# Product-key experts: gathered rows per token, or a dense pass over both tables

### What does this kernel compute?

```python
def peer_ffn(h, w_q, key1, key2, u_tab, v_tab):      # u_tab, v_tab: 16384 x 1024
    # per chunk of 128 tokens
    q = (xc @ w_q).reshape(128, 8, 256)
    s1 = q[..., :128] . key1 ; s2 = q[..., 128:] . key2      # 128 sub-keys each
    v1, i1 = lax.top_k(s1, 16) ; v2, i2 = lax.top_k(s2, 16)
    vs, ci = lax.top_k(all 256 sums v1 + v2, 16)
    expert = i1[ci // 16] * 128 + i2[ci % 16]
    g = softmax(vs)
    act = gelu(einsum('td,thkd->thk', xc, u_tab[expert]))
    return einsum('thk,thkd->td', g * act, v_tab[expert])
```

### What was edited?

The indirect transfers, the dot products and the diagonal matrices are gone. Each layer now treats both chunks (256 tokens) at once. The expert index is split into a first half e1 (128 values, "cells") and a second half e2 (on the partitions). The u table is streamed once per layer in 64 tiles of 1 MB (two cells each, stored transposed); TensorE forms the product of every expert with every token, and ScalarE writes its Gelu to the SBUF array `cells` [e2, e1, token] (128 KB per partition). For each group of four tokens VectorE makes one-hot rows of e1 and e2 for the 128 slots, ScalarE scales those of e2 by the gates, and TensorE multiplies the two, which gives a dense 128x128 matrix of gates per token; VectorE multiplies it into `cells` for pairs that are already there and copies it for the others, which GpSimd multiplies with the activations when they come. The v table is then streamed once in 64 tiles, and TensorE multiplies `cells` with it into four PSUM banks. Weights of the mixers, which had a ring of their own, lie in `cells` while it is not in use; the ring has 4 buffers of 1 MB and the modulation of the shift and scale is applied as columns while the transposed norm is copied. The host stores all weights in tiles contiguous per partition.

```diff
-RING = 9
-GS = 2
-GG = SLOTS // GS
-WR = 5
+PAIRS = NKEY // 2
+GT = 4
+GROUPS_C = P // GT
+RING = 4
+TAIL = 2
+BEFORE = 15
+WITH_0 = 14
+BETWEEN = 22
...
+    def experts(layer, last_mods, next_mods):
+        steps = []
+        for b in range(BLOCKS + 1):
+            if b < BLOCKS:
+                steps.append(("query", layer, b))
+            if b:
+                steps.append(("key", layer, b - 1))
+                if b % 2 == 0:
+                    steps.append(("route", layer, 0, b // 2 - 1))
...
+        steps += spread(acts(BEFORE), last_mods, 2, 2)
+        steps += [("gate", layer, 0), ("slotT", layer, 0)]
+        steps += mixes(0, WITH_0)
+        steps += [("route", layer, 1, h) for h in range(PH)] + acts(BETWEEN)
+        steps += [("gate", layer, 1), ("slotT", layer, 1)]
+        steps += mixes(1, PAIRS - p)
+        steps += spread([("val", layer, q) for q in range(PAIRS - TAIL)], next_mods, 6, 6)
+        return steps + [("tail", layer, c) for c in range(CHUNKS)] + [("finish", layer, c) for c in range(CHUNKS)]
...
# GpSimd
-                    nc.gpsimd.indirect_dma_start(
-                        out=ring[:, n % RING, :], out_offset=None, in_=a[f"uv{layer}"],
-                        in_offset=bass.IndirectOffsetOnAxis(ap=ids[:, v % 2, j:j + 1], axis=0),
-                    ).then_inc(row_in[n % RING], 16)
+            def act_(layer, p):
...
+                pair = cells[:, 2 * p:2 * p + 2, 0:k]
+                nc.gpsimd.tensor_tensor(pair, pair, gtmp[:, p % 2, :, 0:k], ALU.mult).then_inc(paired, 1)
...
# TensorE
-                for s, half in slots:
-                    j = n * GS + s
-                    last = nc.tensor.matmul(acc[half][:, :], diag[:, n % 2, s, :],
-                                            ring[:, j % RING, D + half * NT:D + (half + 1) * NT], ...)
+            def mix(layer, g):
+                pe.wait_ge(hot_ready, nth["hot", layer, g] + 1)
+                bank = open_bank("mix", layer, g)
+                for j in range(GT):
+                    last = nc.tensor.matmul(bank[:, j * NKEY:(j + 1) * NKEY], hot[:, g % 2, 1, j, :],
+                                            hot[:, g % 2, 0, j, :], start=True, stop=True)
+                last.then_inc(full_of("mix", layer, g), 1)
+
+            def act_(layer, p):
...
+                for e in range(2):
+                    for k in range(KC):
+                        last = nc.tensor.matmul(bank[:, e * T:(e + 1) * T], u[:, e, k, :], hT[:, k, :],
+                                                start=k == 0, stop=k == KC - 1)
+                last.then_inc(full_of("act", layer, p), 1)
...
+            def values(layer, p, c, half, e):
+                r = entry["val", layer, p]
+                return nc.tensor.matmul(bank_of("acc", layer, c, half)[:, :], cells[:, 2 * p + e, c * P:(c + 1) * P],
+                                        ring[:, r % RING, e * D + half * NT:e * D + (half + 1) * NT],
+                                        start=p == 0 and e == 0, stop=p == PAIRS - 1 and e == 1)
...
# ScalarE
-                nc.scalar.activation(gel[:, n % 2, :], dots[:, n % 2, :], ACT.Gelu).then_inc(gelued, 1)
+            def hot_(layer, g):
+                c, t = divmod(GT * g, P)
+                act.wait_ge(hot_raw, nth["hot", layer, g] + 1)
+                for j in range(GT):
+                    last = nc.scalar.activation(hot[:, g % 2, 1, j, :], hot[:, g % 2, 1, j, :], ACT.Copy,
+                                                scale=eT[:, c, 2, t + j:t + j + 1])
+                last.then_inc(hot_ready, 1)
+
+            def act_(layer, p):
...
+                if k < T:
+                    last = nc.scalar.activation(cells[:, 2 * p:2 * p + 2, k:T], pair[:, :, k:T], ACT.Gelu)
+                if k:
+                    if n >= 2:
+                        act.wait_ge(paired, n - 1)
+                    last = nc.scalar.activation(gtmp[:, p % 2, :, 0:k], pair[:, :, 0:k], ACT.Gelu)
+                last.then_inc(free_of("act", layer, p), 1)
...
# VectorE
-                    last = nc.vector.tensor_tensor_reduce(
-                        out=ring[:, j % RING, 0:D], in0=ring[:, j % RING, 0:D], in1=h2[:, v % CHUNKS, :], scale=1.0,
-                        scalar=0.0, op0=ALU.mult, op1=ALU.add, accum_out=dots[:, n % 2, s:s + 1])
+            def hot_(layer, g):
...
+                if g >= 2:
+                    wait_full(dve, "mix", layer, g - 2)
+                nc.vector.tensor_tensor(
+                    hot[:, g % 2, :, :, :], iota[:, :].unsqueeze(1).unsqueeze(1).to_broadcast([P, 2, GT, NKEY]),
+                    eT[:, c, 0:2, t:t + GT].unsqueeze(3).to_broadcast([P, 2, GT, NKEY]), ALU.is_equal)\
+                    .then_inc(hot_raw, 1)
+
+            def mix(layer, g):
+                n = pairs_before[layer, g]
+                t = GT * g
+                wait_read(dve, "act", layer, n - 1)
+                wait_read(dve, "act", layer, n - 2)
+                wait_full(dve, "mix", layer, g)
+                gates = bank_of("mix", layer, g)[:, :].rearrange("p (t e) -> p e t", t=GT)
+                here = cells[:, 0:2 * n, t:t + GT]
+                last = nc.vector.tensor_tensor(here, here, gates[:, 0:2 * n, :], ALU.mult)
+                if n < PAIRS:
+                    last = nc.vector.tensor_copy(cells[:, 2 * n:NKEY, t:t + GT], gates[:, 2 * n:NKEY, :])
+                last.then_inc(free_of("mix", layer, g), 1)
```

More of the change, by code:

```diff
@@ L35 @@
 SLOTS = PH * PK
[L36 to L41, removed]
-RING = 9
-GS = 2
-GG = SLOTS // GS
-WR = 5
+PAIRS = NKEY // 2
[6 more added lines that the diff above has]
+BETWEEN = 22
 MOD_TILES = 6 * D // NT
-MIX0_TILES = 4
-MIX1_TILES = 6
+MOD_ROWS = LAYERS * MOD_TILES
 OUT_TILES = D // NT
[L51 to L67, removed]
+IN_TILES = 4
+BLOCKS = 2 * PH
+SCORES = NKEY - BLOCKS
+ROW_PARTS = (2, 5)
+COLUMN_PARTS = {0: 0, 1: 1, 3: 2, 4: 3}
 def trunk(nc, a, out):
@@ L79, in mods, with spread @@
         return steps + [("mod", layer, tiles[-1])]
-    def products(name, v, i):
-        return [(name, v, 2 * i), (name, v, 2 * i + 1), (name + "read", v, i)]
-    def mixer_input(v, tiles):
+    def spread(stages, other, start, step):
         steps = []
[L86 to L151, removed]
@@ L155, in trunk @@
[L155 to L209, removed]
@@ L212, in trunk, with transposed, attention @@
-    through = [2 * max(used[key] for key in load if load[key] == t) + 2 for t in range(len(source))]
-    nth, first_batch, counts, batches = {}, {}, {}, 0
+        other = list(other)
+        for n, s in enumerate(stages):
+            steps.append(s)
+            if n >= start and (n - start) % step == 0 and other:
+                steps.append(other.pop(0))
+        return steps + other
+    def transposed(layer, which):
+        return [("normT", layer, which, b) for b in range(4)]
+    def attention():
+        heads = [(c, h) for c in range(CHUNKS) for h in range(HEADS)]
+        steps = [("qkT", 0, 0), ("qkT", 0, 1), ("pool", 0), ("poolout", 0)]
+        for i in range(len(heads) + 2):
+            if i == 4:
+                steps += [("qkT", 1, 0), ("qkT", 1, 1)]
+            if i == 5:
+                steps += [("pool", 1), ("poolout", 1)]
+            if i < len(heads):
+                steps.append(("score", *heads[i]))
+            if 0 <= i - 1 < len(heads):
+                steps.append(("probT", *heads[i - 1]))
+            if i >= 2:
+                steps.append(("value", *heads[i - 2]))
+            if i == HEADS + 1:
+                steps.append(("attout", 0))
+            if i == HEADS + 3:
+                steps.append(("attT", 0))
+            if i == HEADS + 4:
+                steps.append(("out", 0, 0, 0))
+            if i == HEADS + 6:
+                steps.append(("out", 0, 0, 1))
+        return steps + [("attout", 1), ("attT", 1), ("out", 0, 1, 0), ("out", 0, 1, 1)]
@@ new lines, in experts, with acts, mixes @@
+    def experts(layer, last_mods, next_mods):
[7 more added lines that the diff above has]
+                    steps.append(("route", layer, 0, b // 2 - 1))
+        p = 0
+        def acts(n):
+            nonlocal p
+            made = [("act", layer, p + i) for i in range(n)]
+            p += n
+            return made
+        def mixes(c, n):
+            g0 = c * GROUPS_C
+            made = [("hot", layer, g0), ("hot", layer, g0 + 1)]
+            pairs = acts(n)
+            for j in range(GROUPS_C):
+                made.append(("mix", layer, g0 + j))
+                if j + 2 < GROUPS_C:
+                    made.append(("hot", layer, g0 + j + 2))
+                while pairs and (n - len(pairs)) * GROUPS_C < n * (j + 1):
+                    made.append(pairs.pop(0))
+            return made + pairs
+        steps += spread(acts(BEFORE), last_mods, 2, 2)
[6 more added lines that the diff above has]
+        return steps + [("tail", layer, c) for c in range(CHUNKS)] + [("finish", layer, c) for c in range(CHUNKS)]
@@ new lines, in trunk @@
```

(276 more changed lines are left out.)

1018 lines of the change are left out of this document (471 added, 547 removed).

### What does the profiler show before the change?

One profiled execution on the slowest core, in us unless ns is written; L12 is line 12 of the kernel. 1 busy time (PEld: TensorE's weight loads), 2 busy tenths in 40 slices (PEclk: granted clock), 3 DMA queues, 4 the chain that ended last, 5 costly groups with the idle time before them and its releaser, 6 DMA issues.

```text
span 1764.2 us, 12481 instructions
## 1 busy us (share of the span) xinstructions
PE 1435.3 (81%) x3640; PEld 610.3 (35%) x3640; DVE 1181.2 (67%) x3204; ACT 225.3 (13%) x537; POOL 567.5 (32%) x516
## 2 busy tenths in 40 slices
PE   5988898888887776988896779989888776777776
PEld 1433353433332222433342234344333332222222
DVE  2336956799998445446658853659999975666665
ACT  0211140122111000000001100001111200000000
POOL 0001333433333122323333323333333344444442
PEclk8999899999999888999999889999999889999999
DMA  9987989899998999999999889999998989999996
GB/s 363 377 321 263 388 325 367 354 400 394 411 409 305 406 405 408 413 410 413 413 413 418 338 335 411 411 403 399 342 381 333 354 339 422 422 421 421 421 422 274
DMA packets 141064, 671.48 MB, mean 381 GB/s; under 512 B 10668, under 2 KB 11436, under 8 KB 75460
## 3 DMA queue, kind: packets, MB, share of 16 engines
q0 software_dynamic: 73728, 536.90, 75.5%
q1 hardware_dynamic: 66980, 132.73, 20.3%
q10 hardware_dynamic: 288, 1.05, 0.2%
HBM read 669.60 MB, written 1.05 MB: 380 GB/s over the span
## 4 chain that ended last, share of the span: by engine, by line
PE 38%; DVE 28%; DMA 25%; issue 8%; SPq 1%; ACT 1%; POOL 0%; POOLq 0%; DVEq 0%; ACTq 0%
PE p_acc L644 20%; DMA t_ring<-in_uv,t_ids 17%; PE p_g L484 13%; DVE t_ring L1057 7%; DMA t_wring<-in_ada_w 4%; DVE t_diag L1048 3%; DMA t_wring<-in_conv_w_in 3%; DVE t_hm L994 2%; PE p_g L507 2%; PE p_t L492 1%; DVE t_i L993 1%; DMA t_ring<-in_ada_w 1%; DVE t_hm L1020 1%; DVE t_hm L1023 1%; DVE t_sub L1025 1%
## 5 line engine op out<-in xcount | busy, mean ns | idle before, releaser
L644 PE MATMUL p_acc<-t_ring,t_diag 128*128 128x512 f32 x2048 | 994.8, 634 | 239.0 <-DVE t_diag L1048 238.9
L465 POOL DMA_INDIRECT t_ring<-in_uv,t_ids x512 | 567.3, 1108 | 1173.6 <-PE p_acc L644 990.6
L1057 DVE CUSTOM_DVE_ANT_0 t_ring<-t_ring,t_h 128x1024 f32<-128x1024 f32 x512 | 616.4, 1224 | 289.9 <-DMA t_ring<-in_uv,t_ids 286.0
L644 PEld LDWEIGHTS p_acc<-t_ring,t_diag 128*128 128x128 f32 x2048 | 401.3, 202 | 805.4 <-issue 462.8
L484 PE MATMUL p_g<-t_wring,t_hT 128*128 128x512 f32 x480 | 217.2, 597 | 8.3 <-DMA t_wring<-in_conv_w_in 7.5
L817 ACT ACTIVATE t_gel<-t_dots 128x2 f32<-128x2 f32 x256 | 51.9, 203 | 1238.7 <-DVE t_dots L1057 1238.7
L1048 DVE TENSOR_SCALAR t_diag<-t_ident,t_coef 128x128 f32<-128x128 f32 x512 | 123.8, 284 | 21.3 <-PE p_acc L644 12.4
L484 PEld LDWEIGHTS p_g<-t_wring,t_hT 128*128 128x128 f32 x480 | 91.2, 191 | 124.0 <-issue 112.9
L871 DVE SCALAR_TENSOR_TENSOR t_modsum<-t_adab,t_ident,p_g 128x512 f32<-128x512 f32 x24 | 17.9, 747 | 109.8 <-PE p_g L507 109.7
L507 PE MATMUL p_g<-t_wring,t_silu 128*32 128x512 f32 x304 | 46.5, 720 | 40.6 <-DMA t_wring<-in_ada_w 40.5
L484 PE MATMUL p_g<-t_ring,t_hT 128*128 128x512 f32 x96 | 46.1, 641 | 1.4 <-ACT t_hT L700 1.4
(11 more groups left out here) (123 smaller groups left out, 672.2 us busy)
## 6 DMA issues: line engine op xcount, KB each, us to landing
t_wring<-in_ada_w SPq DMA_DIRECT2D x38, 1024.0 KB, 16.1
t_wring<-in_conv_w_in SPq DMA_DIRECT2D x24, 1024.0 KB, 32.5
t_wring<-in_peer_w_q SPq DMA_DIRECT2D x22, 1024.0 KB, 16.3
t_ring<-in_ada_w SPq DMA_DIRECT2D x10, 1024.0 KB, 14.2
t_ring<-in_uv,t_ids POOLq DMA_INDIRECT x512, 10.6
t_wring<-in_conv_w_out SPq DMA_DIRECT2D x8, 1024.0 KB, 33.5
t_ring<-in_ab_w_in SPq DMA_DIRECT2D x6, 1024.0 KB, 14.3
t_wring<-in_ab_w_in SPq DMA_DIRECT2D x4, 1024.0 KB, 12.3
```

What stands on the lines that cost most here:

```text
L465: nc.gpsimd.indirect_dma_start(out=ring[:, n % RING, :], out_offset=None, in_=a[f"uv{layer}"], in_offset=bass.IndirectOffsetOnAxis(ap=ids[ ...
L644: last = nc.tensor.matmul(acc[half][:, :], diag[:, n % 2, s, :], ring[:, j % RING, D + half * NT:D + (half + 1) * NT], start=g == 0 and s ...
L1057: last = nc.vector.tensor_tensor_reduce(out=ring[:, j % RING, 0:D], in0=ring[:, j % RING, 0:D], in1=h2[:, v % CHUNKS, :], scale=1.0, scala ...
```

### What were the times without the change?

| | before |
|---|---|
| median of 3 | 1770.04 us |
| lowest, highest | 1767.73, 1770.85 us |
| span of the profiled execution | 1764.2 us |
| mean granted TensorE clock | 0.941 |
| PE busy | 1435.3 us (81%) |
| DVE busy | 1181.2 us (67%) |
| POOL busy | 567.5 us (32%) |
| ACT busy | 225.3 us (13%) |
| moved by DMA | 671.48 MB, mean 381 GB/s |

### Faster or slower?

New time over old: 1.4621, so slower.

| | before | after |
|---|---|---|
| median | 1768.99 us (4 runs) | 2585.12 us (4 runs) |
| lowest, highest | 1767.73, 1770.85 us | 2580.53, 2595.01 us |
| ratio to before | | 1.4621, 95% interval 1.4583 to 1.4659 |
| span of the profiled execution | 1764.2 us | 2593.2 us |
| mean granted TensorE clock | 0.941 | 0.957 |

The kernel takes 46% longer. It moves 45% fewer bytes and halves VectorE's work, and TensorE's busy time grows by 1,000 us. The page after shows it at a glance: the engines' busy time, the slices of TensorE, and the chain, of which TensorE now holds 92% (38% before).

The account below looks back on a forecast made before the run. Memory traffic was taken to bound the kernel before; the work then moves to TensorE. 150 us to the first query, two layers 1,084, between them 100, end 10: 1,344, plus 36 for the clock, 1,380 us; range 1,300 to 1,490.

Parts of the forecast that it names:

- The step that failed: TensorE's product price: sixteen 128x512 products in 7.03 us, so 0.43 us each, and 0.215 us for 256 columns.
- Both large terms: TensorE work per layer: 1,024 activation (u) products at 220 us and 512 value products at 220 us.
- the gate products of the mix stages: TensorE in the mix stages: eight 128x128 products take 1.04 us; TensorE needs 1.9 us per group of four tokens.
- The first query: Start of the kernel: 150 us to the first query.
- the 36 us added for the clock: Whole kernel: 36 us added to 1,344 for the granted clock, 0.94 and 0.96 in late stretches before.
- The transfers as its bound: Kernel before: memory traffic bounds it, transfer engines 95 to 100% busy from 700 us on, closely followed by TensorE.
- VectorE's and ScalarE's work in a mix stage: Per group of four tokens: VectorE 1.23 us (one-hots) and 0.7 us (product), ScalarE 4 x 0.37 us.
- Columns set the price, as said: TensorE products: cost goes with columns, so 256 columns take 0.215 us.
- The other side: Whole kernel ends slower than before if mix stages run in series; slower by over 0.2% had chance 0.03.
- mix stages in series at 1,980 us: Mix stages not overlapping: 7.2 us per group, 128 groups take 920 us instead of 320, giving 1,980 us.
- The smaller risk: Vector product in the mix stages: strided operands could add 90 us.

### Why was the prediction wrong?

The forecast was 1,380 us, with 0.96 for faster; it took 2585.12 us, 46% more than before. The main cause is the price of a float32 product on TensorE, which was busy for 94% of the new kernel's span. A call is two instructions, each with a matmul row of its own in the profile, and each takes about the time of two bfloat16 products of as many columns (0.216 against 0.113 us for 256 columns): a call costs 0.43 us for 256 columns, 0.86 us for 512. The dense form has 2,048 and 1,024 such calls, 1,761 us of TensorE (2,048 x 0.43 + 1,024 x 0.86), where the gathering form had 1,024 calls of 512 columns, 880 us. With these products alone read as bfloat16, at 0.26 of the price, the kernel took 1597.0 us (one run).

**The step that failed** is "sixteen 128x512 products take 7.03 us, so 0.43 us each". The 16 of that row are instructions, not calls. Eight calls of the program stand behind them, and a product costs 0.86 us. The profile before already held the check: 512 gathers with two halves each are 1,024 value products, and their group has x2048 rows. The product count of the new kernel was then taken from its code (calls) and the price from the trace (rows), two units. Both large terms, 220 us of u products and 220 us of value products per layer, were half of what they are. So were the gate products of the mix stages, priced from a row of the same kind.

The Trainium skill, page "FP8 and Floating Point Precision", section TensorE Precision Notes, says that true FP32 takes four passes through the array. The runs come close to that: 0.43 us for a float32 call against 0.113 us for the same call in bfloat16, 3.8 times.

Stage by stage in layer 0, from the timelines of TensorE (us). A pair is one u tile, 16 calls of 256 columns; a mix stage turns the chosen slots of a chunk of tokens into dense matrices of gates, in 32 groups of four tokens:

| stage | forecast | float32 (the change) | expert products in bfloat16 |
|---|---|---|---|
| queries, routing of chunk 0, 15 pairs | 80 | 183 (228.6 to 411.8) | 121 (223.1 to 344.2) |
| mix of chunk 0, 14 pairs | 80 | 141 (to 552.5) | 91 (to 435.4) |
| routing of chunk 1 under 22 pairs | 77 | 159 (to 711.5) | 83 (to 518.3) |
| mix of chunk 1, 13 pairs | 80 | 141 (to 852.4) | 97 (to 615.4) |
| values, to the last product | 225 | 463 (to 1315.3) | 210 (to 825.7) |
| sum | 542 | 1,087 | 602 |

The sum is twice the forecast; layer 1 took 1,062 us (1527.1 to 2589.2). Over both layers that is 1,065 of the 1,205 us by which the forecast missed. The rest lies outside these stages: the first query came at 229 us where 150 were forecast, and 212 us passed between the layers where 100 were, less the 36 us added for the clock and 6 at the end (the profiled execution, which this table is from, took 8 us more than the median). How much of that is doubled products is open: TensorE was busy for 194 of the 229 us and 158 of the 212, and waited 33.1 us between the layers for weights of the modulation. No run took it apart.

**What held.** TensorE did not bound the kernel before: with its value products in bfloat16, TensorE's busy time fell by 505 us and the time by 2% only. The transfers as its bound, as forecast, fit a share of 0.95 to 1.01 in that run; no run with fewer bytes tested it. In the new kernel the transfers left the path: with half the bytes of both tables the time was 2581.72 us, the same. VectorE's and ScalarE's work in a mix stage was sized right: a group's one-hots took 1.220 us and each of its four scalings 0.390 us, against 1.23 and 0.37. TensorE's was not: a group was forecast at 1.9 us and took 3.9 (14 pairs at 6.91 us and 32 groups of gate products at 0.90 us are about 125 of the 141 us). Once the expert products were cheap, a mix stage took 91 and 97 us against the 80 forecast. Columns set the price, as said: with 128 of 256 columns in the u products, and as many weight loads as ever, the kernel took 2177.63 us, 407 us less.

**The other side.** The way to a slower kernel that was named, mix stages in series at 1,980 us, was not the one that came. TensorE waited 109.4 us for the scaled one-hots, matmul and weight-load queues added, so at most that much of 2,593. The smaller risk, 90 us more for a strided vector product, did not decide it either: product and copy of a group took 0.83 us together against the 0.7 forecast, and VectorE was busy for 56 of the 141 us of the first mix stage. The range never held the doubled price of the product, the one number on which most of the sum rested. The allowance for the clock mattered little: the mean granted clock was 0.957.

### What carries over to other kernels?

Before a count from the code is multiplied with a duration from the trace, divide the rows of a known group by the calls that made it: here 2,048 rows for 1,024 float32 calls. Trading bytes for products pays only if the engine that takes over has room: this change freed 300 MB of transfers on a kernel whose transfer engines were full, and put 880 us more on a TensorE that was already busy for 1,435 of 1,764 us. In float32 the products cost 3.8 times those in bfloat16, so the same dense form is faster than the gather when both have 16-bit expert products on TensorE and still move float32 tables (1597.0, one run, against 1735.23 us), and much slower when the products are float32.

### What did the runs show of the hardware?

- A float32 matmul of 128x128 weights appears as two matmul and two weight-load rows, 0.112, 0.216 and 0.43 us apart for 128, 256 and 512 columns; in bfloat16 it is one row, 0.113 us for 256 columns and 0.226 for 512. A weight load's row lasts 0.19 us, yet with products of 128 columns these rows follow each other 0.112 us apart.
- The bfloat16 rates above are those of operands read with a stride of two 16-bit elements, out of float32 data in place.
- The granted clock was lower where TensorE had less to do. In the gathering kernel with bfloat16 value products it was 0.55 from 1,200 us on, TensorE busy for 220 of 536 us; in the same stretch with float32 it was 0.96, busy for 435 of 564 us. The two levels are 1.2 and 2.4 GHz, so most of that stretch ran at 1.2. In the last 593 us of the dense kernel, with TensorE busy for 569, it was 0.99.
